# Head of the layer and expert routing: weight loads and constants issued in another order, routing arithmetic rewritten, four result buffers in the norm stage

## The chip, the cores and the metric

One Trainium2 chip, one program on all 8 cores. Each core computes one batch element on its own; the cores share nothing but the chip's memory system. The metric is the device time of the slowest core in microseconds (us); lower is better.

## What is computed

One decoder layer on x of 2048 tokens x 2048 channels (f32 in and out):

1. `proj = rmsnorm(x) @ w_in` (4384 columns). 1024 columns go to a pooling mixer (trailing means over 2, 4, 8 and 16 tokens), 3072 + 288 columns to an RWKV-7 mixer after a token shift `z = p + (p shifted by one token - p) * mu`; the 288 are the low-rank ("lora") inputs of decay, rate and gate. The mixer output goes through `w_out` and is added to x.
2. Cross-attention into rmsnorm(mem) (256 memory tokens, 4 heads), added.
3. A hierarchical mixture of experts, added: per token the best of 4 groups, then the best two of the 4 experts of that group, each a SwiGLU of width 512; 16 experts in all.
4. A final rmsnorm.

## The kernel before, in words

All work lies in one on-chip tensor `big` (every tile shows under that name in the profile) and eight matmul banks `bk`. A small framework issues instructions in program order on each engine and lets an instruction wait for the semaphores of what it reads and overwrites: `reads`, `writes`, and `pws` for a write that need not wait for other writers of the same `Dep`. DMAs are issued from three queues, each in program order: SP (`sp.dma`), ScalarE (`act.dma`) and GpSimd (`pool.dma`, which also converts f32 to bf16). An instruction that waits holds up all that stands behind it on its engine or queue.

**Start (lines 258 to 278).** Eight constant loads on SP and three on GpSimd, all with `writes=[d_const]`, so that each waits for the one before; then two memsets, three small VectorE operations on the constants, and a barrier over all engines. Behind it, GpSimd loads the four small lora weights (442 to 445, all `writes=[d_lw]`), and then the six "head" blocks of `w_in` (`hload`): three lora blocks and the first k, r and v blocks, each 16 x 128 rows by 128 columns. SP loads two gain vectors (`load_gB(0)` and `gB3`, 1 MB each) and then the token tiles.

**Norm stage (`norm_tiles`, 309).** 16 tiles of 128 tokens of x and 2 of mem, each 1 MB: square and sum on ScalarE (326), scale on VectorE (331), transposes on TensorE with eviction by both (344, 346). Three load buffers. Hook `after(i)` runs behind each tile: from tile 4 to 15 it takes six steps of the head generator `hg` (a step is 4 of the 16 matmuls of a column block by 512 tokens), and from tile 8 it issues one conversion of `w_q` to bf16 in device memory (`precast`). So 18 of 24 head groups run between the norm tiles.

**Shifted projection.** Each head group ends in `shift_out` (481): ScalarE writes the shifted half, VectorE (497) adds the rest into a buffer `z`, and SP writes `z` to the scratch tensor `rkv_s` (k, r, v) or ScalarE applies the lora function to it (605 to 609). There are two buffers, `zos`, in turn. Once the norm stage is over (`ndone`), the rest of the projection fills the gaps of the RWKV recurrence, which is 64 iterations in a fixed order, then `w_out`, attention, and a third norm with the router matmul (`n3_a`, `n3_b`), which leaves 20 logits a token in `logits`.

**Routing (1333 to 1575 and 1672 to 1685).** Behind a barrier SP loads the table `mc8`, GpSimd clears six gather buffers (1396), and VectorE computes on all 128 partitions: choice of experts, two matmuls for counts, ranks within each expert (a chain of 15 additions over the 16 token tiles, 1448), a plan that gives 48 tiles of 128 rows to pairs of expert weight loads, the row of every token, `widx` (which weights each pair loads; `wload` gathers them) and, by one-hot matrices and 32 matmuls (1570), `tidx` (which token sits in each row). All scratch has one `Dep`, `d_rt`, so every operation waits for the one before it. `xload` gathers tokens by `tidx`, `emit_T` transposes them. Then the gate values go the same way through three bf16 parts (`rhs3`, 1672 to 1679) and 32 more matmuls (1682), before the first expert tile's `emit_GU`.

**Experts.** 16 steps of three tiles each, weights of the next step gathered while this one computes; a final norm ends the kernel.

Of the kernel before, what the change touches and what calls it, by code (L numbers as in the profile page):

```python
# [13 lines left out]
D = 2048  # L14
# [158 lines left out]
def build(stop=99, dbg=()):  # L173
# [40 lines left out]
    with ExitStack() as es:  # L214
# [46 lines left out]
        sp.dma(blk1, cst[:, 128:256], writes=[d_const])  # L261
        sp.dma(mSI, cst[:, 256:512], writes=[d_const])
        sp.dma(mL, cst[:, 512:640], writes=[d_const])
        sp.dma(i64, cst[:, 640:704], writes=[d_const])
        sp.dma(rcnt, cst[:, 704:768], writes=[d_const])
        sp.dma(pv[:, 0:NPV], pvd, writes=[d_const])
        sp.dma(brow[0:1, :], b_r, writes=[d_const])
        pool.dma(identb, cst[:, 0:128], writes=[d_const])
        pool.dma(rmask, rmask_d[:, 0:512], writes=[d_const])
        pool.dma(cenb, cst[:, 1152:1216], writes=[d_const])  # L270
        pool.op(lambda e: e.memset(onesb, 1.0), writes=[d_const])
        pool.op(lambda e: e.memset(ones1, 1.0), writes=[d_const])
        dve.op(lambda e: e.tensor_scalar(out=pv[:, PV["omka"]:PV["omka"] + 8], in0=pv[:, PV["k_a"]:PV["k_a"] + 8],
                                         scalar1=-1.0, scalar2=1.0, op0=ALU.mult, op1=ALU.add), reads=[d_const], writes=[d_const])
        for o_, i_, n_ in (("omu_rkv", "mu_rkv", 24), ("omu_lo", "mu_lo", 3)):
            dve.op(lambda e: e.tensor_scalar(out=pv[:, PV[o_]:PV[o_] + n_], in0=pv[:, PV[i_]:PV[i_] + n_],
                                             scalar1=-1.0, scalar2=1.0, op0=ALU.mult, op1=ALU.add), reads=[d_const], writes=[d_const])
        fw.barrier()
# [30 lines left out]
        def norm_tiles(al, src_fns, after, deps):  # L309
# [24 lines left out]
            def stage_b(i):  # L334
                xn, dn = xns[i % nbuf]
                src, gd, dst, ddst = src_fns[i]
                for q in range(4):
                    pb, pd = nbr()
                    for j in range(4):
                        kc = q * 4 + j  # L340
                        mm(pb[:, j * 128:(j + 1) * 128], xn[:, kc * 128:(kc + 1) * 128], identb, True, True, [dn, d_const], [pd])
# [79 lines left out]
        Sbs = [(al.bf16(64), Dep()) for _ in range(2)]  # L421
        sets = [dict(AR=r3(al.bf16(8 * 128), 8), BK=r3(al.bf16(8 * 128), 8), vb=al.bf16(512), bonus=al.f32(512), GL=al.f32(8),
# [19 lines left out]
        pool.dma(lw[0:64, :], w2, writes=[d_lw])  # L442
        pool.dma(lw[64:128, :], a2, writes=[d_lw])
        pool.dma(g2a, g2[0:128, :], writes=[d_lw])
        pool.dma(g2b[0:32, :], g2[128:160, :], writes=[d_lw])
# [142 lines left out]
        def lora_group(ws, dw, li, tq, bank, carry):  # L588
# [4 lines left out]
            z, dz = zos[zi[0] % 2]  # L593
# [52 lines left out]
        def hload(i):  # L646
            c0, n = loads.pop(0)
            ws, dw = hbufs[i]
            pool.dma(ws[:, :, 0:n], w_in[i * 128:(i + 1) * 128, 0:16 * n].rearrange("p (k n) -> p k n", k=16), writes=[dw])
# [24 lines left out]
        for i in range(6):  # L674
            hload(i)
# [3 lines left out]
        def after(i):  # L679
            if 8 <= i < 16:  # L680
# [4 lines left out]
        load_gB(0)  # L685
        aln = Alloc(big, M_OFF - 4096, A_OFF)
        memN = r3(aln.bf16(16 * 256), 16)
# [616 lines left out]
        d_junk.r = dict(inherit(ETs[0][1], d_junk).r)  # L1304
        hb3 = [(big[:, P3_OFF:P3_OFF + D], [inherit(*dT[12:16]) for _ in range(4)]), (big[:, P3_OFF + D:P3_OFF + 2 * D], [inherit(*dT[12:16]) for _ in range(4)]),
# [29 lines left out]
        if stop >= 8:  # L1335
# [8 lines left out]
            mc8 = al8.f32(512)  # L1344
            LT = mc8[:, 0:128]
            iop = mc8[:, 128:129]
            jio = mc8[:, 129:145]
            stp = mc8[:, 145:194]
            ei1 = mc8[:, 194:210]
            thr = mc8[:, 210:226]  # L1350
            io128 = mc8[:, 256:384]
            p1a, p2a = al8.f32(16), al8.f32(16)
            pos1i = al8.f32(16).bitcast(I32)
            pos2i = al8.f32(16).bitcast(I32)
# [3 lines left out]
            d_c8, d_pos, d_widx, d_tidx, d_pp = Dep(), Dep(), Dep(), Dep(), Dep()  # L1358
            P8_TOP = al8.top
            sp.dma(mc8, cst[:, 768:1280], writes=[d_c8])  # L1360
            d_junk = Dep()
            NT_ = 16
            rt = [al8.f32(NT_ * 4) for _ in range(12)]
            rt4 = al8.f32(NT_ * 16)
            sel1 = al8.f32(NT_ * 16)
            sel2 = al8.f32(NT_ * 16)
            ind = al8.f32(NT_ * 16)
            tot = r3(al8.f32(NT_ * 16), NT_)
            tcum = r3(al8.f32(NT_ * 16), NT_)
            posall = al8.f32(NT_ * 16)  # L1370
            ptmp = al8.f32(NT_ * 16)
            (cnt, f_, r_, R1, R2, R1c, Gr, nA, ng, Acum, Abase, has, al_, need, ncum, nbase, eA1, tk, tke, fre, frc, frx,
             ue, eB1, jf, nB1, B1, B2, nb1, a1c, a2c, t1c, t2c, bsc, tmp16) = [al8.f32(16) for _ in range(35)]
            Ftot = al8.f32(1)
            pw256, qw256 = al8.f32(256), al8.f32(256)
            one16 = al8.f32(16)
            pos12 = al8.f32(32)
            widxf = al8.f32(2 * NPAIR)
            skp = al8.f32(2 * NPAIR)
            step = r3(al8.f32(32 * 49), 32)  # L1380
            hi32, lo32 = al8.f32(32), al8.f32(32)
            rhs = al8.bf16(32 * 96).rearrange("p (t k h) -> p t k h", t=32, k=2)
            ohl = r3(al8.bf16(32 * 128), 32)
            tokf, tku = al8.f32(NTILE), al8.f32(NTILE)
            pp = al8.f32(32)
            pr = al8.f32(32)
            pbs = [al8.bf16(32) for _ in range(3)]
            rhs3 = al8.bf16(32 * 144).rearrange("p (t k h) -> p t k h", t=32, k=3)
            d_rt = Dep()
            alt = Alloc(big, P8_TOP, 19456)  # L1390
            assert al8.top <= 19456
# [12 lines left out]

            lg = logits[:, :, 0:4]
            le = logits[:, :, 4:20].rearrange("p t (g e) -> p t g e", g=4)
            gmax, gsum, gw, m1, m2 = [rt[i][:, 0:NT_] for i in range(5)]
            goh, gsh, esel, oh1, e2 = [r3(rt[7 + i], NT_) for i in range(5)]
            t4 = rt4.rearrange("p (t g e) -> p t g e", t=NT_, g=4)

            def bc3(v):
                return v.unsqueeze(2).to_broadcast([128, NT_, 4])

            def v4(a):
                return a.rearrange("p (t g e) -> p t g e", t=NT_, g=4)
            R = [d_log, d_rt, d_c8]
            W_ = [d_rt]
            dve.op(lambda e: e.tensor_reduce(out=gmax, in_=lg, axis=AX.X, op=ALU.max), R, W_)
            dve.op(lambda e: e.tensor_tensor(out=goh, in0=lg, in1=bc3(gmax), op=ALU.is_equal), R, W_)
            dve.op(lambda e: e.tensor_tensor(out=gsh, in0=lg, in1=bc3(gmax), op=ALU.subtract), R, W_)  # L1420
            act.op(lambda e: e.activation(out=gsh, in_=gsh, func=AF.Exp), R, W_)
            dve.op(lambda e: e.tensor_reduce(out=gsum, in_=gsh, axis=AX.X, op=ALU.add), R, W_)
            dve.op(lambda e: e.reciprocal(out=gw, in_=gsum), R, W_)
            dve.op(lambda e: e.tensor_tensor(out=t4, in0=le, in1=goh.unsqueeze(3).to_broadcast([128, NT_, 4, 4]), op=ALU.mult), R, W_)
            dve.op(lambda e: e.tensor_reduce(out=esel, in_=t4.rearrange("p t g e -> p t e g"), axis=AX.X, op=ALU.add), R, W_)
            dve.op(lambda e: e.tensor_reduce(out=m1, in_=esel, axis=AX.X, op=ALU.max), R, W_)
            dve.op(lambda e: e.tensor_tensor(out=oh1, in0=esel, in1=bc3(m1), op=ALU.is_equal), R, W_)
# [398 lines left out]
```

How the kernel before makes its waits and increments, by code:

```python
    def _wait(self, tok):  # L45
        sem, val = tok
        if self.waited.get(id(sem), 0) < val:
            self.b.wait_ge(sem, val)
            self.waited[id(sem)] = val
# [20 lines left out]
    def op(self, fn, reads=(), writes=(), pws=(), inc=True):  # L70
        self._collect(reads, writes, pws)
        inst = fn(self.b)
        if inc:
            self.cnt += 1
            inst.then_inc(self.sem, 1)
            tok = (self.sem, self.cnt)
        else:
            tok = (self.sem, self.cnt + 1)
        for d in reads:
            d.r[id(self.sem)] = tok
        for d in writes:
            d.w = tok
            d.r = {}
            d.p = {}
        for d in pws:
            d.p[id(self.sem)] = tok
        return tok
# [4 lines left out]
    def dma_fn(self, fn, reads=(), writes=(), pws=()):  # L92
        if self.dma_slots is None:
            self.dma_slots = [[self.fw.new_sem(f"{self.name}_d{i}"), 0] for i in range(8)]
        self._collect(reads, writes, pws)
        slot = self.dma_slots[self.dma_i % len(self.dma_slots)]
        self.dma_i += 1
        if slot[1] > 0:
            self._wait((slot[0], slot[1]))
        inst = fn(self.b)
        slot[1] += 16
        inst.then_inc(slot[0], 16)
        tok = (slot[0], slot[1])
        for d in reads:
            d.r[id(slot[0])] = tok
        for d in writes:
            d.w = tok
            d.r = {}
            d.p = {}
        for d in pws:
            d.p[id(slot[0])] = tok
        return tok
```

## Time and profile before

| | |
|---|---|
| time, median of 3 runs | 3391.87 us (3379.3 to 3395.99) |
| profiled execution | 3378.54 us, of which the span of its slowest core is 3377.2 us |
| spans of the 8 cores in it | 3319.9 to 3377.2 us |
| TensorE busy | 2736.6 us (81% of the span) |
| VectorE, ScalarE, GpSimd busy | 1405.5, 1241.7 and 697.9 us |
| moved by DMA | 536.68 MB, 159 GB/s on average |

All views are of core 4, the slowest, unless a line says otherwise; times are counted from the start of its span. In the rows, PE, DVE, ACT, POOL and SP are TensorE, VectorE, ScalarE, GpSimd and the sync engine; a name with q is that engine's DMA queue; L497 is line 497. A busy share is an average over stages with different limits, so each part of the change is read in its own stage.

### The profile page before, as it was taken

Reading aid. Unit: us, or ns where it says so; the run is one execution under the profiler, and the core shown is the slowest. Engines: PE = TensorE matmul, PEld = TensorE weight load, DVE = VectorE, ACT = ScalarE, POOL = GpSimd, SP = SyncE. Lnnn points to the kernel's source line nnn. Section 1 sums busy time; section 2 is a strip of 40 time slices with the busy share of each in tenths; the row PEclk is TensorE's granted clock in tenths of the full one; section 3 lists DMA queues with packets and bytes.
Section 4 is the critical chain, followed back from the end, with each engine's and each line's share of the span. In section 5 each row is a group of like instructions: output and inputs, shape, how many; then the busy total and the mean of one; then the engine's idle time right before and its main releaser. Section 6 shows DMA issues by size and latency. Waiting matters only on the chain.

```text
span 3377.2 us, 74057 instructions; the slowest of 8 cores (3319.9 to 3377.2 us)
## 1 busy us (share of the span) xinstructions
PE 2736.6 (81%) x28068; PEld 1479.0 (44%) x28068; DVE 1405.5 (42%) x2567; ACT 1241.7 (37%) x2472; POOL 697.9 (21%) x926
## 2 busy tenths in 40 slices
PE   1778888888888986776899899999991798999940
PEld 1334444444444444554444455466651444444420
DVE  2444455555546554444343333233325322323224
ACT  2554455555555544453221222232220222222223
POOL 0121132233225243221000011000001243333310
PEclk9888899999999997887999999989985899999975
DMA  6858767877876956796698199557643799999858
GB/s 172 169 113 121 122 108 123 134 129 113 129 135 104 142 98 118 124 169 137 167 203 246 52 106 125 158 137 171 162 126 100 223 252 255 245 243 244 230 135 317
DMA packets 142398, 536.68 MB, mean 159 GB/s; under 512 B 28098, under 2 KB 45378, under 8 KB 115938
## 3 DMA queue, kind: packets, MB, share of 16 engines
q0 software_dynamic: 70144, 312.93, 50.9%
q1 hardware_dynamic: 64994, 168.68, 18.5%
q10 hardware_dynamic: 6912, 50.33, 3.8%
q8 instruction: 229, 3.75, 0.5%
q14 instruction: 119, 0.97, 0.1%
HBM read 676.40 MB, written 260.57 MB: 277 GB/s over the span
## 4 chain that ended last, share of the span: by engine, by line
PE 64%; DMA 14%; issue 8%; DVE 7%; ACT 5%; SPq 1%; POOL 1%; ACTq 0%; DVEq 0%; POOLq 0%
PE bk L380 47%; PE bk L227 17%; DMA big<-wgb,big 4%; DMA rkv_s<-big 3%; DMA big<-w_kv 2%; DVE big L1734 1%; SPq L90 1%; DMA h_s<-big 1%; ACT big L1729 1%; DMA big<-w_in 1%; DVE big L1452 1%; DMA big<-w_out 1%; POOL big L528 1%; DMA big<-cst 1%; DMA big<-mem_s 1%
## 5 line engine op out<-in xcount | busy, mean ns | idle before, releaser
L380 PE MATMUL bk<-big 64*64 64x64 bf16 (+8 forms) x23744 | 1980.0, 255 | 298.5 <-issue 85.8
L380 PEld LDWEIGHTS bk<-big 64*64 64x64 bf16 (+3 forms) x23744 | 1096.5, 116 | 1176.4 <-issue 684.3
L227 PE MATMUL bk<-big 128*128 128x512 bf16 (+2 forms) x4324 | 761.9, 340 | 214.7 <-DVE big L1567 51.6
L227 PEld LDWEIGHTS bk<-big 128*128 128x128 bf16 x4324 | 383.0, 102 | 594.0 <-issue 252.6
L1586 ACT ACTIVATE big<-bk 128x512 bf16<-128x512 f32 x120 | 71.7, 597 | 390.3 <-PE bk L227 384.6
L1111 ACT ACTIVATE big<-big 128x512 bf16<-128x512 f32 x128 | 80.4, 628 | 366.2 <-DVE big L1110 362.4
L1588 DVE CAST big<-bk 128x512 bf16<-128x512 f32 x120 | 82.9, 691 | 309.0 <-PE bk L227 309.0
L1110 DVE TENSOR_TENSOR big<-bk,big 128x512 f32<-128x512 f32 x128 | 85.6, 688 | 269.7 <-PE bk L380 159.1
L873 ACT ACTIVATE big<-bk 128x512 bf16<-128x512 f32 x192 | 114.3, 596 | 140.6 <-PE bk L380 138.3
L874 DVE TENSOR_TENSOR big<-bk,big 128x256 bf16<-128x256 f32 x192 | 80.8, 421 | 196.0 <-PE bk L380 195.8
L497 DVE SCALAR_TENSOR_TENSOR big<-bk,big 128x512 f32<-128x512 f32 (+1 forms) x108 | 80.5, 745 | 141.4 <-DMA rkv_s<-big 51.6
L985 ACT ACTIVATE big<-big 128x64 bf16<-128x64 f32 x256 | 66.0, 258 | 180.0 <-DVE big L982 142.7
L528 POOL TENSOR_TENSOR big<-big 128x526 f32<-128x526 f32 (+2 forms) x80 | 92.6, 1157 | 154.8 <-ACT big L518 68.6
L1205 ACT ACTIVATE big<-bk 128x512 bf16<-128x512 f32 (+1 forms) x112 | 66.2, 597 | 157.0 <-PE bk L380 125.9
L982 DVE TENSOR_SCALAR big<-bk,big 128x64 f32<-128x64 f32 x256 | 71.9, 281 | 107.6 <-PE bk L380 82.3
L90 POOL DMA_DIRECT2D wdb<-wd_l x64 | 33.9, 532 | 385.3 <-PE bk L380 317.3
L1658 DVE TENSOR_SCALAR big<-bk,big 128x512 f32<-128x512 f32 x96 | 72.1, 751 | 90.4 <-PE bk L227 90.4
L1656 ACT ACTIVATE big<-bk,big 128x512 f32<-128x512 f32 x96 | 66.0, 687 | 104.9 <-PE bk L227 104.9
L90 POOL DMA_DIRECT2D wub<-wu_l x64 | 34.0, 533 | 315.1 <-PE bk L380 293.7
L1665 POOL DMA_INDIRECT h_s<-big x48 | 77.1, 1607 | 99.7 <-DMA h_s<-big 53.6
L947 ACT ACTIVATE big<-bk 128x512 bf16<-128x512 f32 x64 | 38.2, 597 | 126.1 <-PE bk L380 126.0
L492 ACT ACTIVATE big<-bk,big 128x512 f32<-128x512 f32 (+1 forms) x108 | 74.0, 686 | 27.2 <-PE bk L380 21.5
(183 smaller groups left out, 2272.5 us busy)
## 6 DMA issues: line engine op xcount, KB each, us to landing
big<-x SPq DMA_DIRECT2D x32, 1024.0 KB, 11.7
wgb<-wg_l POOLq DMA_DIRECT2D x64, 512.0 KB
wub<-wu_l POOLq DMA_DIRECT2D x64, 512.0 KB
wdb<-wd_l POOLq DMA_DIRECT2D x64, 512.0 KB
h_s<-big ACTq DMA_DIRECT2D x32, 1024.0 KB, 11.3
big<-h_s SPq DMA_DIRECT2D x32, 1024.0 KB, 11.8
rkv_s<-big SPq DMA_DIRECT2D x96, 256.0 KB, 8.3
big<-rkv_s SPq DMA_DIRECT2D x96, 256.0 KB, 8.4
```

Source lines behind the costliest of these rows:

```text
L90: return self.dma_fn(lambda e: e.dma_start(out=out, in_=in_, **kw), reads, writes, pws)
L227: pe.op(lambda e: e.matmul(o, lhsT=lhsT, rhs=rhs, start=start, stop=stop), reads, writes)
L380: pe.op(lambda e: e.matmul(o, lhsT=lhsT, rhs=rhs, start=st_, stop=sp_), rd, writes, inc=(z == n - 1))
L492: act.op(lambda e: e.activation(out=qb[0:n, 1:513], in_=pb[0:n, :], func=AF.Copy, scale=mu), reads=[pd, d_const], writes=[dq])
L497: dve.op(lambda e: e.scalar_tensor_tensor(out=z, in0=pb[0:n, :], scalar=omu, in1=qb[0:n, 0:512], op0=ALU.mult, op1=ALU.add), reads=[pd, dq ...
L528: pool.op(lambda e: e.tensor_tensor(out=dst[:, lo:528], in0=src[:, lo:528], in1=src[:, lo - sh:528 - sh], op=ALU.add), reads=[dsrc], write ...
L873: act.op(lambda e: e.activation(out=wnn(Wn), in_=pa.rearrange("p (c k t) -> p c k t", c=4, k=2), func=AF.Copy), reads=[pda], writes=[d_WN[ ...
L874: dve.op(lambda e: e.tensor_tensor(out=Wn[:, :, 64:128], in0=r3(pb[:, 0:256], 4), in1=Wc[:, :, 64:128], op=ALU.add), reads=[pdb, d_WP[c]], ...
L1110: dve.op(lambda e: e.tensor_tensor(out=h[:, ds_], in0=pb, in1=h[:, ds_], op=ALU.add), reads=[pd], writes=[dh[dblk]])
L1111: act.op(lambda e: e.activation(out=junk, in_=h[:, ds_], func=AF.Square, accum_out=st[:, dblk:dblk + 1]), reads=[dh[dblk]], writes=[d_junk ...
L1588: dve.op(lambda e: e.tensor_copy(out=o, in_=i), reads, writes, pws)
L1665: pool.dma_fn(lambda e: e.indirect_dma_start(out=h2_s, out_offset=IOA(ap=tidx[:, c:c + 1], axis=0), in_=yo, in_offset=None, bounds_check=B ...
```

## The change

- The constants are loaded from ScalarE's queue without waiting for one another; the identity used by the transposes has its own `Dep`. The barrier is gone. The three small VectorE operations and the four lora weights follow behind norm tile 1.
- The six head blocks are issued at the start of GpSimd's queue, the k, r and v blocks first. The first gain vector is loaded behind the first x tile, the other one behind tile 10.
- While norm tiles run, the shifted results use four buffers in turn. The two added ones lie in space that the recurrence uses later.
- Routing: every scratch tile has its own `Dep`. `mc8` is loaded during the third norm. The two ScalarE functions are off the chain of the counts. Ranks come from one scan over 256 elements. Upper bounds of the intervals are replaced by a sum with a constant; row numbers are split by an integer mask where a comparison with 49 steps and a sum over 1568 elements stood. `widx` and its gathers come before the rows. The 32 matmuls follow group by group. The parts of the gates are computed behind `tidx`, and the 32 gate matmuls stand behind the first `emit_GU`.

```diff
-        sp.dma(identf, cst[:, 0:128], writes=[d_const])
...
-        sp.dma(brow[0:1, :], b_r, writes=[d_const])
-        pool.dma(identb, cst[:, 0:128], writes=[d_const])
...
-        fw.barrier()
+        d_idb = Dep()
+        pool.dma(identb, cst[:, 0:128], writes=[d_idb])
+        act.dma(pv[:, 0:NPV], pvd, pws=[d_const])
+        act.dma(identf, cst[:, 0:128], pws=[d_const])
...
+        act.dma(brow[0:1, :], b_r, pws=[d_const])
+        pool.dma(rmask, rmask_d[:, 0:512], pws=[d_const])
+        pool.dma(cenb, cst[:, 1152:1216], pws=[d_const])
...
             xload(0)
+            load_gB(0)
             xload(1)
...
+        zos4 = zos + [(big[:, al.top + i * 512:al.top + (i + 1) * 512], Dep()) for i in range(2)]
...
-            z, dz = zos[zi[0] % 2]
+            z, dz = zos[zi[0] % 2] if ndone else zos4[zi[0] % 4]
...
-        for i in range(6):
+        first = [loads.pop(0) for _ in range(6)]
+        for i in (3, 4, 5, 0, 1, 2):
             hload(i)
...
         def after(i):
+            if i == 1:
+                pv_ops()
+                pool.dma(lw[0:64, :], w2, pws=[d_lw])
...
+            if i == 10:
+                sp.dma(gB3, gB[3], writes=[d_g3])
             if 8 <= i < 16:
                 precast(1, True)
...
-        load_gB(0)
...
-        sp.dma(gB3, gB[3], writes=[d_g3])
...
-        ndeps.append(d_g3)
+        ndeps += [d_g3, zos4[2][1], zos4[3][1]]
...
         def n3_a(tt, h, dh, st, d_st):
             xnb, dxb = xnb3[tt % 2]
+            if tt == 3:
+                d_c8.r = dict(inherit(d_const).r)
+                sp.dma(mc8, cst[:, 768:1280], writes=[d_c8])
...
-            for tt in range(1, NT_):
-                dve.op(lambda e: e.tensor_tensor(out=tcum[:, tt, :], in0=tcum[:, tt - 1, :], in1=tot[:, tt - 1, :], op=ALU.add), R, W_)
+            scan_(incl, tot2, rst)
...
-            tt_(W3, je(Abase), jj(jio), ALU.is_le)
-            tt_(Q3, je(Acum), jj(jio), ALU.is_gt)
-            tt_(W3, W3, Q3, ALU.mult)
-            tt_(W3, W3, je(ei1), ALU.mult)
-            red_(eA1, W3)
+            tt_(Wb[1], je(Abase), jj(jio), ALU.is_le)
+            red_(eA1, Wb[1])
+            ts_(eAx, jio, Acum[:, 15:16], ALU.is_ge, -16.0, ALU.mult, (Acum,))
+            tt_(eA1, eA1, eAx, ALU.add)
...
-            tt_(step, pos12.unsqueeze(2).to_broadcast([128, 32, 49]), stp.unsqueeze(1).to_broadcast([128, 32, 49]), ALU.is_ge)
-            red_(hi32, step)
...
-            tt_(step[:, :, 0:48], step[:, :, 0:48], step[:, :, 1:49], ALU.subtract)
+            cp_(posi, pos12)
+            ts_(loi, posi, 127, ALU.bitwise_and)
+            cp_(lo32, loi)
+            tt_(hi32, pos12, lo32, ALU.subtract)
+            tt_(step, hi32.unsqueeze(2).to_broadcast([128, 32, 48]), stp[:, 0:48].unsqueeze(1).to_broadcast([128, 32, 48]), ALU.is_equal)
...
+                tt_(ohl[tb], lo32[:, tb * 8:(tb + 1) * 8].unsqueeze(2).to_broadcast([128, 8, 128]), io128.unsqueeze(1).to_broadcast([128, 8, 128]), ALU.is_equal)
+                for b8 in range(8):
+                    tq = tb * 8 + b8
+                    mm(pinv[:, 0:96], ohl[tb][:, b8, :], rhs[:, tq, :, :].rearrange("p k h -> p (k h)"), tq == 0, tq == 31, [dd(ohl[tb]), dd(rhs)], [pdinv])
...
                 emit_GU(t, t + 1, t - 1 if j > 0 else None)
+                if j == 0:
+                    gates()
```

## Rows read from the trace of the kernel before

**Rows 1.** Spans and granted clock of single cores.

```profile
core 4: 3377.2 us, clock 0.906
...
core 6: 3319.9 us, clock 0.912
```

**Rows 2.** Busy time by stretch: us, engines, PEclk, DMA share, GB/s.

```profile
1.00:26.60 25.60, 0.00 (x0) 0.00 (x0) 0.52 (x3) 0.00 (x0) 2.28 (x5) 1.00 0.13 25
...
49.90:77.60 27.70, 7.47 (x65) 6.55 (x66) 16.58 (x22) 11.54 (x20) 3.37 (x8) 1.00 1.02 258
...
128.60:152.00 23.40, 11.96 (x79) 5.92 (x76) 4.57 (x7) 6.74 (x10) 1.73 (x6) 0.81 1.00 139
```

**Rows 3.** Timeline of the start: us, duration, engine, line, tiles, idle before.

```profile
1.06 9.98 SPq L90 DMA_DIRECT2D big<-cst  x6
...
27.25 0.54 POOL L90 DMA_DIRECT2D big<-w  x1 [1.81 <-DVE big L276]
...
39.92 1.28 ACT L326 ACT_TABLE_LOAD   x1 [39.92 <-DMA big<-x]
...
46.71 1.86 PE L227 MATMUL bk<-big 128*128 128x128 bf16 x16 [46.71 <-DMA big<-x]
...
49.93 3.23 POOL L90 DMA_DIRECT2D big<-w_in  x6
...
77.59 7.25 PE L380 MATMUL bk<-big 128*128 128x512 bf16 x24 [8.52 <-DMA big<-w_in]
```

**Rows 4.** Waits of the norm stage, cores 4, 6, 7: us, times, longest.

```profile
DVE big L497 <- DMA rkv_s<-big: 15.2, 1, 15.2
...
DVE big L497 <- DMA rkv_s<-big: 11.1, 2, 9.1
...
DVE big L497 <- DMA rkv_s<-big: 19.5, 3, 14.4
```

**Rows 5.** Timeline of the norm stage, after a wait.

```profile
151.95 0.75 DVE L497 SCALAR_TENSOR_TENSOR big<-bk,big 128x512 f32<-128x512 f32 x1 [15.16 <-DMA rkv_s<-big]
```

**Rows 6.** Timeline of the routing.

```profile
2544.43 0.18 DVE L1329 COPY big<-bk 128x20 f32<-128x20 f32 x1 [4.01 <-PE bk L380]
...
2547.82 10.55 POOL L1396 MEMSET big<- 128x2048 bf16 x6
...
2548.18 0.22 DVE L1418 TENSOR_REDUCE big<-big 128x16 f32<-128x64 f32 x1 [3.57 <-DMA big<-cst]
...
2551.19 0.22 DVE L1422 TENSOR_REDUCE big<-big 128x16 f32<-128x64 f32 x1 [1.78 <-ACT big L1421]
...
2556.63 1.78 DVE L1433 TENSOR_SCALAR big<-big 128x16 f32<-128x16 f32 x1 [1.69 <-ACT big L1432]
...
2614.41 2.72 PE L227 MATMUL bk<-big 128*128 128x96 bf16 x32 [51.57 <-DVE big L1567]
...
2618.48 0.21 DVE L1575 TENSOR_TENSOR big<-big 128x48 int32<-128x48 f32 x1
...
2623.95 1.86 PE L227 MATMUL bk<-big 128*128 128x128 bf16 x16 [6.81 <-DMA big<-hn_s,big]
...
2636.35 12.42 PE L227 MATMUL bk<-big 128*128 128x144 bf16 x80 [10.54 <-DVE big L1452]
```

**Rows 7.** Groups by shape, VectorE, 2540 to 2645 us: count, busy, mean ns, idle.

```profile
L1452 DVE TENSOR_TENSOR big<-big 128x256 f32<-128x256 f32 x25 | 10.7, 427 | 2.6
```

**Rows 8.** Timeline: four VectorE operations without a wait, fifteen with one, one alone.

```profile
2518.68 2.48 DVE L1110 TENSOR_TENSOR big<-bk,big 128x512 f32<-128x512 f32 x4
...
2563.69 4.08 DVE L1448 TENSOR_TENSOR big<-big 128x16 f32<-128x16 f32 x15
...
2366.72 0.69 DVE L1110 TENSOR_TENSOR big<-bk,big 128x512 f32<-128x512 f32 x1 [5.07 <-PE bk L380]
```

**Rows 9.** Waits from 210 to 420 us on cores 4 and 6.

```profile
DVE big L497 <- DMA rkv_s<-big: 30.6, 4, 13.3
...
DVE big L497 <- DMA rkv_s<-big: 8.9, 4, 3.4
```

More of the change, by code:

```diff
@@ L646, in hload @@
         def hload(i):
-            c0, n = loads.pop(0)
+            c0, n = first[i]
             ws, dw = hbufs[i]
@@ L1368, in build @@
[L1368 to L1387, printed above, removed]
@@ new lines, in over, with v_, tt_, ts_ @@
+            def over(a, n):
+                o = a.offset if a.dtype != BF16 else a.offset // 2
+                return inherit(*[d for lo_, hi_, d in dreg if lo_ < o + n and o < hi_])
+            def v_(o, ins, fn, xr=(), xw=(), eng=None):
+                (eng or dve).op(fn, [dd(i) for i in ins] + list(xr), [dd(o)] + list(xw))
+            def tt_(o, a, b, op, xr=(), xw=()):
+                v_(o, (a, b), lambda e: e.tensor_tensor(out=o, in0=a, in1=b, op=op), xr, xw)
+            def ts_(o, a, s1, op0, s2=None, op1=None, ex=()):
+                if op1 is None:
+                    v_(o, (a,) + ex, lambda e: e.tensor_scalar(out=o, in0=a, scalar1=s1, scalar2=None, op0=op0))
+                else:
+                    v_(o, (a,) + ex, lambda e: e.tensor_scalar(out=o, in0=a, scalar1=s1, scalar2=s2, op0=op0, op1=op1))
@@ new lines, in build @@
+            gmax, gsum, m1, m2 = [rf(NT_) for _ in range(4)]
+            goh, gsh, esel, oh1, e2, e3 = [r3(rf(NT_ * 4), NT_) for _ in range(6)]
+            rt4, ind, tot2, rst, incl, posall, sel1, sel2 = [rf(256) for _ in range(8)]
+            Wb = [r3(rf(256), 16) for _ in range(6)]
+            (f_, r_, R1, R2, R1c, Gr, nA, ng, Acum, Abase, al_, ale, need, ncum, nbase, eA1, eAx, tke, fre, frc, frx,
+             ue, uex, eB1, jf, nB1, B1, B2, nb1, a1c, a2c, t1c, t2c, bsc, one16, same) = [rf(16) for _ in range(36)]
@@ new lines, in build @@
+            p1a, p2a, gw = rf(16), rf(16), rf(16)
+            Ftot = rf(1)
+            pos12, lo32, hi32 = rf(32), rf(32), rf(32)
+            posi, loi = rf(32).bitcast(I32), rf(32).bitcast(I32)
+            widxf, skp = rf(2 * NPAIR), rf(2 * NPAIR)
+            step = r3(rf(32 * 48), 32)
+            rhs = rf(32 * 96, "b").rearrange("p (t k h) -> p t k h", t=32, k=2)
+            ohl = [r3(rf(8 * 128, "b"), 8) for _ in range(4)]
+            tokf, tku = rf(NTILE), rf(NTILE)
+            pp, pr = rf(32), rf(32)
@@ new lines, in build @@
+            v_(tokf, (), lambda e: e.tensor_copy(out=tokf, in_=pinv[:, 48:96]), [pdinv])
+            ts_(tokf, tokf, 128.0, ALU.mult, -128.0, ALU.add)
+            v_(tokf, (tokf,), lambda e: e.tensor_tensor(out=tokf, in0=pinv[:, 0:48], in1=tokf, op=ALU.add), [pdinv])
+            dve.op(lambda e: e.tensor_tensor(out=tidx, in0=tokf, in1=tku, op=ALU.add), [dd(tokf), dd(tku)], [d_tidx])
+            for z in range(3):
+                if z == 1:
+                    cp_(pbs[1], pp)
+                    cp_(pr, pbs[1])
+                    tt_(pp, pp, pr, ALU.subtract)
+                if z == 2:
+                    cp_(pbs[2], pp)
+                tt_(rhs3[:, :, z, :], step, pbs[z].unsqueeze(2).to_broadcast([128, 32, 48]), ALU.mult)
@@ new lines, in gates @@
+            def gates():
+                pgt, pdgt = nb()
+                for tb in range(32):
+                    mm(pgt[:, 0:144], ohl[tb // 8][:, tb % 8, :], rhs3[:, tb, :, :].rearrange("p k h -> p (k h)"), tb == 0, tb == 31, [dd(ohl[tb // 8]), dd(rhs3)], [pdgt])
+                dve.op(lambda e: e.tensor_copy(out=gate, in_=pgt[:, 0:48]), [pdgt], [d_gate])
+                for z in (1, 2):
+                    dve.op(lambda e: e.tensor_tensor(out=gate, in0=pgt[:, z * 48:(z + 1) * 48], in1=gate, op=ALU.add), [pdgt, d_gate], [d_gate])
+                for i, (yo, dyo) in enumerate(yos):
+                    dyo.r = dict(over(yo, D).r)
@@ L1581, in build @@
+            assert all(lo_ >= alt.top for lo_, hi_, d in dreg for x_ in [p1a, p2a, gw, pp, pr, step, rhs3, *pbs, *ohl] if d is dd(x_))
+            yos = [(alt.f32(D), Dep()) for _ in range(4)]
             evi = [0]
```

348 lines of the change are left out of this document (159 added, 189 removed).

## Prediction

> **What bounds the kernel now.** I read the spans of all cores first. They lie between 3320 and 3377 us at nearly one clock, and core 4 sets the time [rows 1]; all that follows is worked out on core 4. Its profiled execution took 3378.54 us, 1.3 us more than its span.
>
> Next I read busy time by stretch and looked for stretches in which neither TensorE nor the DMA engines work, since the change adds and removes no large matmul. From 1 to 26.6 us the DMA engines are busy for 0.13 of the time and TensorE does nothing. From 49.9 to 77.6 us it is the other way round: DMA share 1.02 and 258 GB/s, while TensorE waits. From 128.6 to 152 us the DMA share is 1.00 again, but only 139 GB/s move [rows 2].
>
> The timeline says why. Constants go one after the other until the barrier falls at 26.6 us; then the lora weights go one after the other from 27.25 us, so that the six head blocks are issued only at 49.93 us, behind x tiles that already fill the engines. The first norm tile starts at 39.92 us, and the first head group at 77.59 us, having waited 8.5 us for its weights [rows 3]. Later in the norm stage VectorE (L497) waits for a result buffer that is still being written to `rkv_s`: 15.2 us in one wait on core 4, 11.1 and 19.5 us on cores 6 and 7 [rows 4]. VectorE is in order, so scale and eviction of the next tile stand behind it, and TensorE behind them [rows 5].
>
> The routing is the last gap. The last logits are written at 2544.6 us and the first expert transposes start at 2623.95 us; TensorE waits 51.6 us for one chain on VectorE, then 6.8 us for the gathered tokens, then 10.5 us for the gates [rows 6]. Every microsecond of that chain is on the path.
>
> **The change part by part.**
>
> *Start.* Before a head group can run, what lands is x tiles 0 to 4 (5.24 MB), a gain vector (1.05), constants (0.6), the lora weights (0.59) and at most all six blocks as bf16 (2.75): 10.2 MB by the shapes in the code. At 258 GB/s [rows 2] that is 39.7 us. From its first load at 1.1 us on, the fifth tile is there at 40.8 us. From landing to the end of its transposes the first tile took 46.71 + 1.86 - 39.92 = 8.65 us, of which 1.28 us is a table load [rows 3], so 7.4 us. The first head group then starts near 48 us and not at 77.59: **29 us**. If only three blocks are through by then (1.2 MB less, 4.6 us), and the lora weights too come later (2.3 us), it is 36. If the deferred gain vector and the lora weights cost their DMA time later (1.64 MB, 6.4 us), it is 22. The eight issues on ScalarE's queue and the memsets are hidden by the wait for the first x tile; without that cover they cost some 4 us, at 0.5 us an issue (six took 3.23 us on GpSimd [rows 3]).
>
> *Four buffers.* The 15.2 us [rows 4] are not all won. A DMA engine that is busy all the time at 139 GB/s [rows 2] will also deliver the next x tiles late, since they stand in the same SP queue behind the write. Two more buffers cover two more groups, 32 matmuls; at 7.25 us for 24 [rows 3] that is 9.7 us. The gain vector that now comes behind tile 10 adds 1.05 MB to just this stretch, 4 to 7.5 us of transfer. What is late next is the x tile. I take **8 us**, with 0 and 15 as bounds. The added buffers hold groups 14 and 15 of 18, which are written out before the recurrence uses their space, so I see no new wait there.
>
> *Routing, up to `tidx`* (2544.6 to 2618.7 us). The table load goes: 3.1 us of the 3.57 us before the first operation [rows 6]; the twelve norm tiles that follow its new place hide it. The two round trips to ScalarE go, with the operations behind them: 1.8 us before L1422, 1.7 us before L1433, and 3.1 us for L1422, L1423 and L1433 to L1435 (1.78 us and four at about 0.3): 6.6 us. The matmul that the counts need goes first of two: 1 us. From the first operation to the end of both matmuls 14.7 us passed (2548.18 to 2614.41 - 51.57 [rows 6]); 7.0 are left. Between the matmul result and the 32 matmuls stand 110 VectorE operations in 51.4 us, all in a row. Afterwards I count 86: 28 over 256 elements (36 before), one scan over 256 (0.7 us), 45 over 16, four over 32, and eight large ones. The 256-element operation costs 427 ns and 0.10 us of gap [rows 7], the 16-element one 0.28 us [rows 8], the large ones 10.4 us in all. If each still waits for the one before, that is 0.7 + 14.8 + 12.6 + 1.2 + 10.4 = 39.7 us. But many are now ordered so that they need not wait. Four operations without a wait took 2.48 us, 0.69 us alone and so 0.60 us for each further one, 0.09 us less than its duration; the fifteen additions that wait start every 0.28 us, 0.10 us more than their duration [rows 8]. So a free order saves up to 0.19 us an operation. With a third of the 78 small ones free I get 35 us, with all of them 25. The 32 matmuls are issued in four groups, of which one is left at the end; six small operations for the gates come in front: 3.3 us for 4.4.
>
> The Trainium skill (VectorE: DVE Perf Modes, "The DRAIN you can't avoid" and "Rules for kernel authors") says of chained VectorE operations that the drain happens whatever the semaphores, so that only their number counts. By that rule the chain stays at 39.7 us; the trace differs by the 0.19 us above.
>
> Against the change stands a collision. GpSimd clears its six buffers from 2547.82 to 2558.37 us, and the one `tensor_scalar` that fell into that time (L1433) took 1.78 us for 16 elements and ended with the clearing [rows 6]. The new chain has reached its first `tensor_scalar` by about 2556 us, and five more fall beside the issue of the weight gathers. I charge 3.5 us, with 0 and 7 as bounds.
>
> The Trainium skill (SBUF — State Buffer, "Who interferes with whom") has it that such an operation and GpSimd exclude each other for a whole instruction, which agrees with those 1.78 us. By it each `tensor_scalar` loses at most one clearing, 1.76 us.
>
> Sum: start near 2545.1, to the matmul 7.0, copy and chain 35.5, collisions 3.5, tail 3.3: `tidx` at 2594.4, **24 us** earlier. Bounds: 16 (dependent chain, all collisions) and 33.
>
> *Gates.* TensorE's 10.5 us wait [rows 6] holds 8.4 us of gate work on VectorE, which now runs while the tokens are gathered; the second eviction of the first transposes waits some 2 us for its end. That would be 6 us, but the weight gathers of the second step lose the same lead. I take **4 us**, bounds 0 and 7.
>
> *The rest* of the kernel is a fixed order and should only shift.
>
> Sum: 29 + 8 + 24 + 4 = 65 us, so 3313.5 us against the profiled 3378.5. That execution is the fastest of the four times known (the three others: 3379.3, 3391.87 and 3395.99); their mean is 3386, from which 65 us lead to **3321 us**. From the case's own bounds, not all at one end: 3300 to 3342.
>
> **Rivals.**
>
> 1. *The order buys nothing.* VectorE takes the chain at its full 39.7 us: 4.7 us less, 3326 us. For it: the many sums that are still dependent. Against it: [rows 8].
> 2. *The transfers bound the head.* Start 22, buffers 0, routing 16: 38 us, 3348 us. For it: the DMA shares of 1.0 [rows 2] and that x stands behind the slow write. Against it: the same transfers had 25 idle microseconds before.
> 3. *Later waits shrink too.* Core 4 loses 30.6 us to the same `rkv_s` wait from 210 to 420 us, core 6 only 8.9 [rows 9]; if another timing gives core 4 the luck of core 6, 22 us more are won: 86 us, 3300 us. The buffers there stay two, which speaks against it.
> 4. *Nothing is left, or it is slower.* One mechanism: the same write to `rkv_s` after the norm stage. 87 of the 96 writes follow it, with two buffers in turn. If eight cores that start sooner collide so that the four long waits [rows 9] become more, each added wait at their mean of 7.7 us, six of them leave 65 - 46 = 19 us, about what a measurement can tell; from 11 on (85 us lost) the kernel is slower by more than 0.5%, 3406 us. Against it: the waits grow out of bytes in flight, and no bytes are added.
>
> That the change doesn't do what it says is no rival of weight: the serial loads and the barrier are gone from the program order.
>
> **How the numbers follow.** A difference under 0.5% (17 us) is no difference that a measurement of this kernel shows. Forecast 0.54, rival 1 0.10, rival 2 0.15, rival 3 0.09, rival 4 with nothing left 0.07, slower 0.05. Faster is the first four, 0.88; same 0.07; slower 0.05. The range 3295 to 3357 us takes in the forecast, rivals 1 and 2 and about half of rival 3, and leaves out some 0.18.
>
> **What would show it.** First norm tile on ScalarE near 10 us; first head group near 48 us; no L497 wait over 8 us in the norm stage; norm stage over some 37 us sooner. The time from the last logits to `tidx` near 50 us, the stretch between matmul result and the last one-hot operation near 36 us; gate matmuls behind the first `emit_GU` without a wait of TensorE. The prediction is wrong if x tiles arrive later than one in 7 us once the head groups run, or if the L497 waits grow after the norm stage.

## The result and the profile after

The changed kernel took 3293.95 us (median of four runs, 3281.65 to 3407.17) beside 3385.59 us for the kernel before: a ratio of 0.9715 with an interval of 0.9667 to 0.9764, so 92 to 96 us less. The forecast was 65 less, 3321 us, and the time lies 1 us below the range. In some executions of either kernel the cores of a die, or of both, are granted a lower clock; these are left out of all ratios, and where hardly any other is left (the second gain vector moved, the three edits the first time) only single stages are read.

The spans of single cores, to be read against [rows 1]:

```profile
core 4: 3289.4 us, clock 0.912
...
core 7: 3244.5 us, clock 0.915
```

The clock is nearly as before (0.906 and 0.912 on core 4; in its long stretch from the norm stage to the first logits 0.92 both times), so the time came out of the work. To see where, I took from the traces of all eight cores when each stage ends, by the first or last instruction of a line (the clearing of `em` ends the norm stage; the copies of the logits, `tidx`, and the Silu mark the others). Means of the eight cores in one execution, in us:

| stage | before | changed | changed, second time |
|---|---|---|---|
| start to end of norm stage | 198.4 | 168.9 | 169.5 |
| to the first logits (recurrence, attention) | 1994.0 | 1993.1 | 2002.9 |
| to the last logits (third norm) | 327.5 | 326.6 | 326.3 |
| to `tidx` | 74.0 | 42.3 | 42.3 |
| to the first Silu | 27.5 | 17.7 | 18.1 |
| to the last Silu (experts) | 583.4 | 579.7 | 581.1 |
| to the last scale of the final norm | 132.5 | 131.5 | 131.1 |

Three stages became shorter on every core: the norm stage by 24 to 36 us (mean 29.5), the routing up to `tidx` by 31.7 on each, the stretch to the first Silu by 8 to 11 (mean 9.7), together 70.9. The stretch from norm to logits differs from core to core by some 40 us (1972 to 2018 before, 1976 to 2012 after), and in its mean by 10 us between two executions of one kernel.

**Head.** Busy time by stretch on core 4 (columns as in [rows 2]):

```profile
1.00:26.60 25.60, 3.73 (x32) 3.25 (x32) 7.12 (x11) 9.60 (x14) 6.40 (x13) 1.00 0.93 245
26.60:52.70 26.10, 5.59 (x48) 5.10 (x50) 11.81 (x19) 9.24 (x16) 1.20 (x3) 1.00 1.03 221
100.00:122.00 22.00, 18.90 (x99) 8.61 (x98) 8.74 (x11) 9.11 (x13) 3.58 (x9) 0.91 1.13 189
```

The first 25 us, in which the DMA engines had 0.13 of their time to do, now carry 245 GB/s. The timeline, beside [rows 3]:

```profile
1.51 4.83 ACTq L90 DMA_DIRECT2D big<-cst  x6
...
3.68 2.70 POOL L90 DMA_DIRECT2D big<-w_in  x5
...
8.53 1.28 ACT L328 ACT_TABLE_LOAD   x1 [8.53 <-DMA big<-x]
...
42.04 0.17 DVE L276 TENSOR_SCALAR big<-big 128x8 f32<-128x8 f32 x1 [12.25 <-DMA big<-cst]
...
46.34 1.87 PE L227 MATMUL bk<-big 128*128 128x128 bf16 x16 [15.74 <-DVE big L333]
...
52.71 6.92 PE L383 MATMUL bk<-big 128*128 128x512 bf16 x23 [0.22 <-issue]
```

The first head group starts at 52.7 us and not at 77.6. A wait is new: L276 and L279, the three small operations on the constants, wait until 42 us for the last of the constants, which were issued by 7 us and landed late, beside the bulk loads. From the list of DMA issues up to 60 us, with size and median time from issue to landing:

```profile
big<-x SPq DMA_DIRECT2D x8, 1024.0 KB, 11.5
...
big<-cst ACTq DMA_DIRECT2D x2, 32.0 KB, 33.4
```

VectorE is in order, so the statistics of tile 3 (tiles count from 0) and TensorE (15.7 us idle) stand behind it. Later in the stage, the waits on core 4 that answer to [rows 4], and the squares that they hold up:

```profile
ACT big L328 <- DMA big<-x: 11.9, 3, 5.5
```

```profile
107.29 1.91 ACT L328 ACTIVATE big<-big 128x2048 bf16<-128x2048 f32 x1 [3.42 <-DMA big<-x]
...
121.31 1.91 ACT L328 ACTIVATE big<-big 128x2048 bf16<-128x2048 f32 x1 [5.54 <-DMA big<-x]
...
135.21 1.91 ACT L328 ACTIVATE big<-big 128x2048 bf16<-128x2048 f32 x1 [2.93 <-DMA big<-x]
```

No wait for `rkv_s` over 3.2 us is left on any core, but every core now waits 10 to 13 us for x. The three tiles above come 14 us apart. By the prediction's own sign (x tiles later than one in 7 us once the head groups run) it is wrong here: the transfers are what is late in this part of the stage, while the DMA engines are busy throughout (share 1.13 from 100 to 122 us).

**Routing.** Timeline on core 4, beside [rows 6]:

```profile
2509.14 0.18 DVE L1350 COPY big<-bk 128x20 f32<-128x20 f32 x1 [4.01 <-PE bk L383]
2510.21 0.22 DVE L1409 TENSOR_REDUCE big<-big 128x16 f32<-128x64 f32 x1 [0.89 <-DVE big L1350]
...
2512.51 10.56 POOL L1455 MEMSET big<- 128x2048 bf16 x6
...
2516.63 0.42 DVE L1489 COPY big<-bk 128x256 f32<-128x256 f32 x1 [0.36 <-PE bk L227]
...
2519.60 3.50 DVE L1401 TENSOR_SCALAR big<-big 128x16 f32<-128x16 f32 x1
...
2524.70 0.70 DVE L1397 TENSOR_TENSOR big<-big 128x16 f32<-128x16 f32 x4
...
2542.64 6.56 DVE L1397 TENSOR_TENSOR big<-big 128x768 bf16<-128x768 f32 x6
...
2551.46 0.21 DVE L1590 TENSOR_TENSOR big<-big 128x48 int32<-128x48 f32 x1
...
2558.54 1.87 PE L227 MATMUL bk<-big 128*128 128x128 bf16 x16 [8.40 <-DMA big<-hn_s,big]
...
2561.63 9.67 PE L227 MATMUL bk<-big 128*128 128x512 bf16 x50 [1.22 <-DMA big<-hn_s,big]
```

From the copy of the matmul result (2516.63) to the last one-hot operation (2549.20) pass 32.6 us, of which one `tensor_scalar` of 16 elements takes 3.50: it ends with GpSimd's clearing, at 2523.1. The first expert matmuls follow 1.2 us behind the first transposes; the 10.5 us that TensorE waited for the gates [rows 6] are gone.

### The profile page after: what moved, and what is told of

Read it like the earlier page. It is cut to its first block, busy times and chain, and to the rows that moved or that the text cites. A ratio compares the mean times of both kernels' runs of the same rounds, so it can differ in the third digit from the quotient of the medians.

```text
span 3289.4 us, 73533 instructions; the slowest of 8 cores (3244.5 to 3289.4 us)
## 1 busy us (share of the span) xinstructions
PE 2666.3 (81%) x27659; PEld 1476.0 (45%) x28068; DVE 1398.0 (43%) x2544; ACT 1241.4 (38%) x2472; POOL 699.6 (21%) x926
## 4 chain that ended last, share of the span: by engine, by line
PE 66%; DMA 10%; issue 9%; DVE 7%; ACT 5%; SPq 2%; POOL 1%; ACTq 0%; DVEq 0%; another core or an unknown queue 0%; POOLq 0%
PE bk L383 46%; PE bk L227 20%; DMA big<-wgb,big 2%; DMA rkv_s<-big 2%; DMA big<-w_kv 2%; SPq L90 1%; DVE big L1758 1%; DMA big<-cst 1%; ACT big L1753 1%; DMA big<-x 1%; DMA h_s<-big 1%; POOL big L528 1%; DMA big<-mem_s 1%; DMA big<-rkv_s 0%; ACT big L881 0%
## 5 line engine op out<-in xcount | busy, mean ns | idle before, releaser
L383 PE MATMUL bk<-big 64*64 64x64 bf16 (+5 forms) x23414 | 1917.9, 253 | 334.6 <-issue 134.2
L227 PE MATMUL bk<-big 128*128 128x512 bf16 (+2 forms) x4245 | 752.5, 337 | 158.7 <-DVE big L333 73.6
```

The costliest lines, as they stand in the source:

```text
L227: pe.op(lambda e: e.matmul(o, lhsT=lhsT, rhs=rhs, start=start, stop=stop), reads, writes)
L383: pe.op(lambda e: e.matmul(o, lhsT=lhsT, rhs=rhs, start=st_, stop=sp_), rd, writes, inc=(z == n - 1))
```

## The experiments

Ratios are to the kernel before in the same runs; microseconds are worked out with its mean of 3385.6. Stage lengths are means of the eight cores in one execution, as in the table.

### Does the gain add up, and how much of it is chance?

The changed kernel once more, with nothing edited.

> The changed kernel itself once more, in more rounds and beside more runs of the kernel before. Its stages explain a gain of some 71 us in the mean over the cores (norm stage 29.5, last logits to first Silu 41.4), its first comparison gave 96. Theory 1: the rest is chance, since the time is that of the slowest of eight cores, and the stage of the recurrence differs by 20 us and more from core to core and from run to run; then the ratio comes out nearer to 0.977 (71 to 80 us less) and the mean span of the cores falls by as much. Theory 2: the rest is an effect of the change in the later stages; then the ratio stays at 0.971 to 0.973 (90 to 98 us).

Ratio 0.9768 (0.9713 to 0.9823), 79 us less. That interval, 60 to 97 us, takes in both theories. The mean span of the cores, over four executions, was 3278.5 us beside 3351.3, 73 less, which is what the stages explain; the stages were those of the table. This speaks for theory 1, and doesn't rule out some effect behind the edited stages.

The head's part alone: the changed kernel with the routing of the kernel before.

```diff
-            scan_(incl, tot2, rst)
...
+            for tt in range(1, NT_):
+                dve.op(lambda e: e.tensor_tensor(out=tcum[:, tt, :], in0=tcum[:, tt - 1, :], in1=tot[:, tt - 1, :], op=ALU.add), R, W_)
```

> The kernel before with the head's part of the change alone (loads, constants, four buffers), its old routing. Theory 1 (the parts add up): the norm stage ends 29.5 us sooner in the mean over the cores, as in the changed kernel, nothing behind it changes by more than the cores differ among themselves, and the time falls by 25 to 35 us. Theory 2 (the head's earlier start also changes the later waits for rkv_s on the slowest core): the time falls by 40 us or more, with the gain behind the norm stage between its end and the first logits. Theory 3 (prediction): 37 us.

Ratio 0.9892 (0.9849 to 0.9936), 37 us less; the norm stage ended at 169.1 us, 29.4 sooner, and to the first logits passed 1995.3 us. The stage says theory 1; the whole time lies on the prediction's 37, but its interval (22 to 51) doesn't tell the theories apart.

The routing's part alone: the kernel before with the new routing, and its old head with the barrier.

```diff
-        pool.dma(identb, cst[:, 0:128], writes=[d_idb])
-        act.dma(pv[:, 0:NPV], pvd, pws=[d_const])
...
+        pool.dma(identb, cst[:, 0:128], writes=[d_const])
...
+        fw.barrier()
```

> The kernel before with the routing's part of the change alone, its old head. Theory 1 (the parts add up): from the last logits to the first Silu 41 us less on every core, as in the changed kernel, and the time falls by 38 to 45 us. Theory 2 (the prediction's size): 28 us. Theory 3: the new routing also shortens the expert stage of the slowest core; then the time falls by 50 us or more and the stretch from the first to the last Silu is about 10 us shorter on cores 4 and 5, as it is in the changed kernel (11 and 12 us).

Ratio 0.9853 (0.9802 to 0.9904), 50 us less; last logits to `tidx` 42.3 us, to the first Silu 18.3 more: 40.9 us less in the mean (38 to 43 on each core). The experts took 582.8 us beside 583.4, so theory 3 falls. In the mean span of the cores the two parts gave 32.8 and 41.4 us against 3352.1, the mean over 31 executions of the kernel before; the sum, 74, is what the changed kernel itself gave the second time (73). Over all its seven executions it gave 79.5, so the parts add up within what the executions differ by.

### The head

Two result buffers in the norm stage (the line below stands in two places, for the k, r and v groups and for the lora groups; both are edited).

```diff
-            z, dz = zos[zi[0] % 2] if ndone else zos4[zi[0] % 4]
+            z, dz = zos[zi[0] % 2] if ndone else zos4[zi[0] % 2]
```

> The changed kernel with two result buffers in the norm stage in place of four, all else as changed. Read by the end of the norm stage (the clearing of em), mean of the eight cores, against the changed kernel. Theory 1 (the prediction's term): two more buffers are worth 8 us, so the stage ends about 8 us later and waits of L497 for rkv_s of 10 to 20 us are back on several cores. Theory 2: the wait for the buffer was mostly a wait for the same slow transfers, and the x tiles that come next were late anyway; the L497 waits come back, the waits for x shrink by as much, and the stage ends 0 to 4 us later. If the time of the whole kernel changes by much more than the stage does, the rest comes from later stages and not from the buffers.

The norm stage ended at 176.2 us, 7.2 later. On core 4:

```profile
DVE big L497 <- DMA rkv_s<-big: 19.6, 1, 19.6
...
ACT big L328 <- DMA big<-x: 0.2, 1, 0.2
```

Over the cores the waits for `rkv_s` were 16 to 24 us, mean 21, and those for x fell from 11.5 to 2. So the x tile is what is late next, as the prediction said; of 21 us that the buffers take away, 7 remain. Theory 1. Ratio 0.9811 (0.978 to 0.9842); the mean span of the cores, over six executions, was 3285.7 us, 7.2 above that of the changed kernel's second comparison.

The three small operations behind tile 3 in place of tile 1.

```diff
+            if i == 3:
+                pv_ops()
             if i == 1:
-                pv_ops()
```

> The changed kernel with the three small VectorE operations on the constants behind norm tile 3 in place of tile 1. Theory 1: in the changed kernel they wait for constants that land only at 42 us, and hold up the statistics of tile 2 and all that stands behind; without that the first head group starts 6 to 10 us sooner than at 52.7 us on core 4, and the norm stage ends 3 to 8 us sooner. Theory 2: the transfers set the pace of the head, the x tiles behind tile 3 come no sooner, and the first head group moves by less than 3 us. The kernel's time follows by the same amount in either case, so about 0 to 8 us.

```profile
40.52 0.16 DVE L276 TENSOR_SCALAR big<-big 128x8 f32<-128x8 f32 x1
41.63 5.73 PE L383 MATMUL bk<-big 128*128 128x512 bf16 x23 [0.22 <-issue]
```

The wait is gone, and the first head group starts at 40 to 44 us on the eight cores, 9 sooner. The norm stage ended at 164.9 us, 4.0 sooner: the wait was on the path, but more than half of what its removal gives is taken back later in the stage, where the waits for x rise from 11.5 to 17.7 us a core. The kernel's ratio, 0.9771 (0.9731 to 0.9812), doesn't show 4 us.

The second gain vector behind tile 13 in place of 10.

```diff
-            if i == 10:
+            if i == 13:
                 sp.dma(gB3, gB[3], writes=[d_g3])
```

> The changed kernel with the second gain vector loaded behind norm tile 13 in place of tile 10. Theory 1 (the prediction's 4 to 7.5 us of transfer charged to this stretch): x tiles from 100 to 135 us come sooner, the waits of the square for x there (12 us in sum on core 4) shrink, and the norm stage ends 2 to 7 us sooner than the 168.9 us of the changed kernel (mean of the cores). Theory 2: the bytes only move to where they hold up the next tiles or the last two; the stage ends within 2 us of it.

The norm stage ended at 167.5 us, 1.4 sooner, as theory 2 has it. Its core 4 was granted 0.82 of the clock from 60 to 100 us beside 0.97 in the changed kernel, so this alone doesn't settle it. The three edits at once, below, do: there the stage ends at 164.5 us, beside 164.9 with the constants' edit alone. The bytes only move.

### The routing

Every routing operation of VectorE waits for the one before.

```diff
-                (eng or dve).op(fn, [dd(i) for i in ins] + list(xr), [dd(o)] + list(xw))
+                (eng or dve).op(fn, [dd(i) for i in ins] + list(xr), [dd(o)] + list(xw) + ([] if eng else [d_ser]))
```

> The changed kernel in which every routing operation of VectorE waits for the one before, as all of the old routing's did; count, sizes and order stay. Read from the last logits to tidx (42.3 us as changed, 74.0 before). Theory 1 (the prediction: a free order saves up to 0.19 us an operation): 6 to 12 us longer, 48 to 54 us, and from the matmul result to the last one-hot operation about 40 us in place of 32.6. Theory 2 (rival 1: only the count matters): within 1 us of 42.3, and the gain of the order is nothing.

From the last logits to `tidx` 53.7 us in place of 42.3, on every core. The 256-element operations of this kernel, then of the changed one, by shape (as in [rows 7]):

```profile
L1398 DVE TENSOR_TENSOR big<-big 128x256 f32<-128x256 f32 x22 | 9.4, 425 | 2.3
```

```profile
L1397 DVE TENSOR_TENSOR big<-big 128x256 f32<-128x256 f32 x22 | 8.9, 420 | 0.5
```

Their durations barely change. The gaps do, by 1.8 us; and 8.9 us are less than 22 times 420 ns, since in the changed kernel operations overlap. The four operations that take 0.70 us at 2524.70 above take here 1.26, and one `tensor_scalar` still meets a clearing of GpSimd's:

```profile
2491.16 1.62 DVE L1402 TENSOR_SCALAR big<-big 128x16 f32<-128x16 f32 x1
...
2495.22 1.26 DVE L1398 TENSOR_TENSOR big<-big 128x16 f32<-128x16 f32 x4
```

Between four operations lie three starts, and each comes 0.19 us sooner when the operation need not wait, the difference that the prediction read from [rows 8]. From matmul result to last one-hot operation passed 41.9 us. The clearing cost 1.45 of it (1.62 in place of 0.17), which leaves 40.4 for a chain that waits throughout. Rival 1 falls: the order is worth 11 us.

The six gather buffers cleared by ScalarE.

```diff
-                pool.op(lambda e: e.memset(xsl, 0.0), writes=[dxs])
...
+                act.op(lambda e: e.activation(out=xsl, in_=ones1[:, 0:1].to_broadcast([128, D]), func=AF.Copy, scale=0.0), reads=[d_const], writes=[dxs])
```

> The changed kernel with the six gather buffers cleared by ScalarE behind its Sigmoid in place of GpSimd. Theory 1: the first tensor_scalar of the chain, 3.50 us for 16 elements in the changed kernel, was held up by GpSimd's clearing; it takes about 0.2 us, and the stretch from the last logits to tidx falls from 42.3 to about 39 us. Theory 2: it was held up by something else, or the copies on ScalarE hold up the chain as much; then the stretch stays within 1 us of 42.3.

```profile
2515.81 0.18 DVE L1401 TENSOR_SCALAR big<-big 128x16 f32<-128x16 f32 x1
...
2544.33 0.21 DVE L1590 TENSOR_TENSOR big<-big 128x48 int32<-128x48 f32 x1
```

0.18 us in place of 3.50, and the stretch takes 39.0 us in place of 42.3 on every core: theory 1, the whole 3.3 us was on the path.

The gate matmuls ahead of the first `emit_GU`.

```diff
+            gates()
             wload(1, 0, (0, 1))
...
-                if j == 0:
-                    gates()
```

> The changed kernel with the 32 gate matmuls and their three additions ahead of the first emit_GU, where they stood before; the parts of the gates stay computed behind tidx. Read from tidx to the first Silu (17.2 to 18.2 us as changed, 25.8 to 29.4 before; mean over the cores about 10 us between them). Theory 1 (the position matters): TensorE waits for the parts of the gates again and runs 32 matmuls of 144 columns ahead of the first expert tile, and the stretch grows by 4 to 10 us. Theory 2 (the earlier parts alone won it, or the gathers set the end): it grows by no more than the matmuls themselves, 2 to 3 us, or by nothing.

From `tidx` to the first Silu 19.0 us in place of 17.7 and 18.1: theory 2. The place of the matmuls is worth 1 us. What is left of the 9.7 is the gate work on VectorE. In the kernel before it ran from 2627.91 to 2636.21 us, between the first transposes and the gate matmuls that waited for it [rows 6]; its first and last operation:

```profile
2627.91 0.40 DVE L1672 COPY big<-big 128x16 f32<-128x16 f32 x1
...
2634.45 1.76 DVE L1452 TENSOR_TENSOR big<-big 128x1536 bf16<-128x1536 f32 x1
```

Now it runs behind `tidx`, while the tokens are gathered. In this experiment it ends at 2502.04 us, and TensorE goes through the transposes and the gate matmuls in one run, having waited for the tokens alone:

```profile
2503.99 13.45 PE L227 MATMUL bk<-big 128*128 128x128 bf16 x96 [9.44 <-DMA big<-hn_s,big]
```

### The recurrence, and the three waits together

One result buffer behind the norm stage.

```diff
-            z, dz = zos[zi[0] % 2] if ndone else zos4[zi[0] % 4]
+            z, dz = zos[0] if ndone else zos4[zi[0] % 4]
```

> The changed kernel with one result buffer in place of two for the k, r and v groups behind the norm stage; each group's write to rkv_s must end before the next result is written. Theory 1 (waits for rkv_s are on the path of the recurrence, and their differences are most of what the cores differ by): the waits of L497 there grow from some 30 us a core to well over 100, and the stage from the end of the norm to the first logits grows by about as much, a microsecond for each. Theory 2 (the fixed order has slack that hides them): the waits grow as much, the stage by less than half of it.

Core 4, from the end of the norm stage to the first logits, here and in the changed kernel's second execution:

```profile
DVE big L497 <- DMA rkv_s<-big: 184.6, 39, 17.1
...
DVE big L497 <- DMA rkv_s<-big: 29.2, 5, 11.9
```

The cores' mean was 189 us of such waits beside 32 in the changed kernel's second execution, and the stage took 2108.2 us beside 2002.9: 105 us for 157, two thirds of a microsecond each, between the theories. So these waits are in good part on the path. Over 88 stages (eleven of the runs, eight cores each) with two buffers the waits, 14 to 60 us, go with the length of the stage (correlation 0.62, 1.3 us for each). That they are part of what the cores differ by rests on this alone; the rest of the spread isn't explained.

The three edits at once (constants, gain vector, clearing by ScalarE), twice.

```diff
+            if i == 3:
+                pv_ops()
             if i == 1:
-                pv_ops()
...
-            if i == 10:
+            if i == 13:
...
-                pool.op(lambda e: e.memset(xsl, 0.0), writes=[dxs])
...
+                act.op(lambda e: e.activation(out=xsl, in_=ones1[:, 0:1].to_broadcast([128, D]), func=AF.Copy, scale=0.0), reads=[d_const], writes=[dxs])
```

> The changed kernel with three edits: the constants' three VectorE operations behind norm tile 3, the second gain vector loaded behind tile 13 in place of 10, and the six gather buffers cleared by ScalarE in place of GpSimd. If each wait named in the profile of the changed kernel is on the path: 4 us from the first (as measured alone), 2 to 5 us from the second, 3.3 us from the third, in sum 9 to 12 us less than the changed kernel of the same runs in the mean over the cores. If another transfer or wait takes their place: 3 to 5 us. The time of the slowest core may hide either.

There is no ratio; the stretch to `tidx` took 39.0 us.

> The kernel of the three edits once more, since nearly all its executions were disturbed. In the mean over the cores 9 to 12 us less than the changed kernel (3278.5 us mean span of the cores, ratio 0.977 to the kernel before) if all three waits are on the path; 3 to 5 us less if only the clearing is, whose 3.3 us showed in the routing already. So a ratio of 0.973 to 0.976, against 0.977 for the changed kernel.

Ratio 0.9692 (0.9659 to 0.9725), 104 us less, and 3257.9 us in the mean of the cores. Its stages show 8.4 us of this against the changed kernel's second execution: the norm stage ends at 164.5 us (as with the first edit alone, so the gain vector gave nothing), the stretch to `tidx` is 3.3 us shorter. The mean of the cores is 21 us below that of the changed kernel's second comparison and 15 below that of all its seven executions; the rest of either isn't in a stage that was edited. By its stages it is the fastest version here, by 8 us; its ratio alone doesn't show that, since the interval overlaps with those of the changed kernel.

## Why the prediction was wrong

Term by term, by the mean of the cores:

| term | predicted | measured | from |
|---|---|---|---|
| Start | 29 (22 to 36) | 22.2 | norm stage with two buffers, 176.2 beside 198.4 |
| Four buffers | 8 (0 to 15) | 7.2 | 176.2 beside 168.9 |
| Routing up to `tidx` | 24 (16 to 33) | 31.7 | 74.0 beside 42.3 |
| Gates | 4 (0 to 7) | 9.7 | 27.5 beside 17.7 |
| sum (before rounding) | 65 | 70.9 | |

The stages alone would have left the time inside the range: 70.9 us from 3386 are 3315. That their sum is only 6 us off is partly luck, since a term too high by 7 stands against two too low by 8 and 6. Three terms were mis-sized, and the rest of the miss is what no term held.

*Routing: the step that failed* is "with a third of the 78 small ones free I get 35 us". The count was right: 39.7 us for a chain that waits throughout, 40.4 measured. The price of a wait was right too, 0.19 us. But 41.9 - 32.6 = 9.3 us, and with both collisions taken out (1.45 and 3.3) 40.4 - 29.3 = 11.1 of the 14.8 us were saved, and not a third of them. In the trace of core 4, 49 of the 78 small operations start before the one ahead of them has ended, and none in the serial kernel: nearly two thirds were free. The prediction gives no reason for its third. Nor is its upper bound of 33 the end of its own terms: all of them free and no collision would be 38. The collision, 3.3 us for a predicted 3.5, came where it was expected. The tail and the stretch to the matmul were off by less than 1 us each.

*Gates.* The 8.4 us of VectorE work were named. The step that failed is the deduction of 4 us, for a late eviction and for weight gathers that lose their lead: all of the 10.5 us wait went, the second eviction waited 0.2 us, and the expert matmuls 1.2.

*Start* came out at its lower bound. The 258 GB/s were nearly met (245 and 221), and the first square began at 9.8 us as forecast, behind the table load. But the sum held the constants as bytes and not as a wait: it costed their issues and the memsets, and said nothing of the three small VectorE operations behind tile 1, which waited 12.25 us for the last of these transfers. That is 9 us of the first head group and 4 of the stage. Where the other 3 went isn't shown; that the waits for x rise once this wait is gone points to the later transfers. Rival 2 had the 22 for this term, though more than half of the miss is this one wait; in the buffers it was wrong.

*Four buffers* was right in size and mechanism.

*What no term held.* The median fell by 92 us, the stages explain 71. Over 31 executions of the kernel before, from the later comparisons, and seven of the changed kernel, from both of its own, the mean time fell by 85.8 us, from 3385.6 to 3299.8, which lies inside the range; the mean span of the cores fell by 79.5, and the slowest core stands 25.8 us above that mean in place of 32.2. The three stages hold 70.9 of the 79.5. The other 8.6 lie in stages that were not edited, and the mean span itself differs from execution to execution (standard deviation 6.9 us before, 10.1 after), so whether they are chance stays open. In the table they don't show, since its execution of before was itself 7 us short (mean span 3344.8 beside 3352.1). The first comparison's 96 holds some 10 us of luck besides: its three executions average 3289.9, all seven 3299.8. Whether the slowest core's 6 us are an effect of the change stays open: with two buffers it stood at 31.9 again, but in six executions. Rival 3's and rival 4's change of the waits for `rkv_s` didn't come: from the norm stage to the logits they were 32 us a core in the mean, 29 before, and 30.5 beside 36.5 on core 4. The range was made from core 4's bounds alone, and had no term for which core is slowest.

## What to carry to other kernels

When a chain of small operations is reordered, count which of them really depend on the one just ahead; a shared dependency object that made all wait cost 11 of 54 us here. Where an in-order engine waits for a small load that lands late, put its reader behind the work that doesn't need it (that was worth 4 us here), or the load in front of the bulk loads (not tried). Where the slowest of eight cores is timed, compare stages by the mean of the cores: single executions differ by more than most edits.

## What the runs showed of the hardware

A `tensor_scalar` of 16 elements was held for 3.50 us, over two of GpSimd's clearings (1.76 us each), and ended with the last; with the clearing elsewhere it took 0.18 us. The prediction worked out from the Trainium skill (SBUF — State Buffer, "Who interferes with whom") that it loses at most one clearing; here it lost two. Operations of 16 elements that need not wait start some 0.09 us apart, half of their duration of 0.17; with a wait they start 0.28 us apart. The Trainium skill (VectorE: DVE Perf Modes, "Rules for kernel authors") has it that for chained operations the count matters and not the semaphores; the 11.4 us that the serial kernel lost at the same count differ. Of the constants issued by 7.3 us, each of at most 128 KB, the last is waited for until 42 us, while the x tiles of 1 MB beside them took 11.5 us from issue to landing (median).
